# Two token blocks run the merge, output and query stages ahead of the expert gathers; three run them among the gathers

**Trace summary.** The page is one execution under the profiler, slowest core; times in us unless marked ns, Lnnn a source line. Parts: engine busy times, 40 slices in busy tenths (PEclk is TensorE's granted clock), DMA queues, the critical chain, the costliest instruction groups (busy, mean ns, idle before and its releaser), DMA issues. The chain is left out here.

```text
span 7384.3 us, 54543 instructions
## 1 busy us (share of the span) xinstructions
PE 4684.8 (63%) x17745; PEld 2642.6 (36%) x17745; DVE 4318.9 (58%) x8379; ACT 1230.2 (17%) x2468; POOL 3117.2 (42%) x2796
## 2 busy tenths in 40 slices
PE   7898968887080807080888989688870817171616
PEld 4785555434030303030347855554340303020202
DVE  2552273006879787878325422720078797989773
ACT  3421331001010101010134213310010101010101
POOL 0000020000777777877600000200007777777776
PEclk8999978999595959595989999899985959595859
DMA  3001100140999999999930011001419999999998
GB/s 131 23 0 46 46 0 35 52 160 29 359 381 366 376 352 379 343 370 351 370 119 14 0 46 46 0 35 52 160 36 372 381 370 379 369 375 375 362 344 332
DMA packets 470594, 1538.84 MB, mean 208 GB/s; under 512 B 46572, under 2 KB 59010, under 8 KB 470194
## 3 DMA queue, kind: packets, MB, share of 16 engines
q0 software_dynamic: 368640, 1342.34, 48.3%
q1 hardware_dynamic: 101730, 193.75, 7.4%
HBM read 1524.90 MB, written 13.63 MB: 208 GB/s over the span
## 5 line engine op out<-in xcount | busy, mean ns | idle before, releaser
L1031 PE MATMUL ps<-slab,arena 128*128 128x512 f32 x1600 | 763.0, 618 | 1873.9 <-DMA slab<-in_peer_v,peer_idxs 1688.0
L1031 PEld LDWEIGHTS ps<-slab,arena 128*128 128x128 f32 x1600 | 292.8, 194 | 2340.7 <-DMA slab<-in_peer_v,peer_idxs 1876.7
L1988 POOL DMA_INDIRECT slab<-in_peer_u,peer_idxs x640 | 737.3, 1152 | 761.0 <-DVEq L1827 566.6
L1853 DVE CUSTOM_DVE_ANT_0 slab<-slab,arena 128x1024 f32<-128x1024 f32 x640 | 776.5, 1226 | 104.3 <-DMA slab<-in_peer_u,peer_idxs 87.6
L1988 POOL DMA_INDIRECT slab<-in_peer_v,peer_idxs x640 | 683.0, 1067 | 195.1 <-issue 167.1
L624 PE MATMUL ps<-hT,slab 128*128 128x512 f32 (+1 forms) x2560 | 712.8, 440 | 7.0 <-DVE arena L1452 5.2
L1359 ACT ACTIVATE arena<-consts,arena 128x128 f32<-128x128 f32 x800 | 313.7, 400 | 1278.1 <-PE ps L1031 1273.8
L1853 DVE CUSTOM_DVE_ANT_0 hT<-hT,arena 128x1024 f32<-128x1024 f32 x400 | 486.2, 1224 | 53.8 <-DMA hT<-in_peer_u,peer_idxs 42.5
L1031 PE MATMUL ps<-hT,arena 128*128 128x512 f32 x960 | 450.8, 605 | 103.5 <-DMA hT<-in_peer_v,peer_idxs 96.5
L624 PEld LDWEIGHTS ps<-hT,slab 128*128 128x128 f32 x2560 | 395.7, 193 | 323.5 <-issue 322.8
L1988 POOL DMA_INDIRECT hT<-in_peer_u,peer_idxs x400 | 458.6, 1146 | 121.9 <-issue 121.9
(11 more groups left out here) (303 smaller groups left out, 8408.1 us busy)
## 6 DMA issues: line engine op xcount, KB each, us to landing
slab<-in_w_in SPq DMA_DIRECT2D x38, 2048.0 KB, 7.8
slab<-in_ada_w SPq DMA_DIRECT2D x24, 2048.0 KB, 9.1
slab<-in_w_branch SPq DMA_DIRECT2D x12, 1024.0 KB, 6.9
arena<-x_scratch SPq DMA_DIRECT2D x4, 2560.0 KB, 11.0
slab<-in_peer_u,peer_idxs POOLq DMA_INDIRECT x640, 6.3
slab<-in_peer_v,peer_idxs POOLq DMA_INDIRECT x640, 6.4
slab<-in_w_out SPq DMA_DIRECT2D x4, 2048.0 KB, 8.0
slab<-in_peer_wq SPq DMA_DIRECT2D x4, 2048.0 KB, 7.8
```

The source lines that it names most:

```text
L1031: last = mm(ps[4 + half][:, :], diag[i % DIAGS], ring[j % RING][:, 512 * half:512 * half + 512], start=(i == 0), stop=(j == PE_SLOTS[-1]))
L1853: v.tensor_tensor_reduce(out=ring[j % RING], in0=ring[j % RING], in1=PK["h"], scale=1.0, scalar=0.0, op0=ALU.mult, op1=ALU.add, accum_out= ...
L1988: g_.indirect_dma_start(out=ring[s], out_offset=None, in_=rows_of, in_offset=bass.IndirectOffsetOnAxis(ap=PKU["idxs"][:, n * SLOTS + j:n * ...
```

**Starting point.**

| | before |
|---|---|
| time, median of 3 runs | 7380.62 us (7364.11 to 7393.68) |
| the profiled execution | 7386.57 us, span 7384.3 us |
| busy, share of the span | TensorE 63%, VectorE 58%, GpSimd 42%, ScalarE 17% |
| DMA moved | 1538.84 MB, of it 1342.34 MB by the gathers' queue |

**Computes.**

```python
def _token_mix(h, p, lb, rot, s0):
    ...
    o_hg = _rmsnorm(o_hg, p['branch_norm_w'][2]) * jax.nn.silu(heads(hg_g))
    branches = jnp.stack([o_dn, o_rt, o_hg], 2).reshape(b, t, 3, MIX_W).astype(dt)
    proj_b = jnp.einsum('btnm,nmd->btnd', branches, p['w_branch'])
    gates = jax.nn.sigmoid(merge.astype(f32).reshape(b, t, 3, D_MODEL)).astype(dt)
    mixed = jnp.sum(gates * proj_b, axis=2)
    return mixed @ p['w_out'], (f_dn, f_rt, f_hg)

def _peer(h, wq, subkeys, u_tab, v_tab):
    b, t, d = h.shape
    blocks = h.reshape(-1, PEER_BLOCK, d)

    def block(xb):
        qry = (xb @ wq).reshape(PEER_BLOCK, R_HEADS, 2, HALF_KEY)
        s = jnp.einsum('prsk,snk->prsn', qry, subkeys).astype(jnp.float32)
        s1, i1 = lax.top_k(s[:, :, 0], PEER_TOPK)
        s2, i2 = lax.top_k(s[:, :, 1], PEER_TOPK)
        cand_s = (s1[..., :, None] + s2[..., None, :]).reshape(PEER_BLOCK, R_HEADS, PEER_TOPK * PEER_TOPK)
        cand_i = (i1[..., :, None] * N_KEYS + i2[..., None, :]).reshape(PEER_BLOCK, R_HEADS, PEER_TOPK * PEER_TOPK)
        top_s, top_pos = lax.top_k(cand_s, PEER_TOPK)
        idx = jnp.take_along_axis(cand_i, top_pos, axis=-1)
        gate = jax.nn.softmax(top_s, axis=-1).astype(xb.dtype)
        u = jnp.take(u_tab, idx, axis=0)
        act = jax.nn.gelu(jnp.einsum('prkd,pd->prk', u, xb))
        v = jnp.take(v_tab, idx, axis=0)
        return jnp.einsum('prk,prkd->pd', gate * act, v)

    return lax.map(block, blocks).reshape(b, t, d)

def _layer(x, cond, p, lb, rot, s0):
    mod = jax.nn.silu(cond) @ p['ada_w'] + p['ada_b']
    sh1, sc1, g1, sh2, sc2, g2 = jnp.split(mod[:, None, :], 6, axis=-1)
    h = x * (1.0 + sc1) + sh1
    mix, finals = _token_mix(h, p, lb, rot, s0)
    x = _layernorm(ALPHA * x + g1 * mix, p['ln_g'][0], p['ln_b'][0])
    h = x * (1.0 + sc2) + sh2
    ffn = _peer(h, p['peer_wq'], p['peer_subkeys'], p['peer_u'], p['peer_v'])
    x = _layernorm(ALPHA * x + g2 * ffn, p['ln_g'][1], p['ln_b'][1])
    return x, finals
```

**Patch.** The five blocks form two groups: A is blocks 3 and 4, B is blocks 0, 1 and 2. The modulation rows are computed ahead of the merge, stored to DRAM and read back spread over the partitions. Group A then runs merge (256 columns), output and query stages. Its first block is routed for two heads on VectorE, and the gathers start; each head's gathers wait for that head's routing alone. The other six heads and the 24 merge steps of group B (384 columns) are interleaved with the first block's dot products, and group B's output and query stages with those of the second block. The merge, branch, output and query weights are loaded once for each group. While the blocks of A gather, the ring has 8 buffers, for the blocks of B 21. The last steps of a block (gate, residual, layer norm) are interleaved with the next block's dot products; the token block is read from and written to DRAM by itself. In extract (`...` marks what is left out):

```diff
+        for g in GRP:
+            first, part = (0, "a") if g == "A" else (1, "b")
+            for i in range(6):
+                hf, m = divmod(i, 3)
+                declare(("merge", g, m, hf), "in", C_MERGE + m * D + hf * 512, f"s{(first + i) % 2}")
+                declare(("branch", g, m, hf), ("branch", m), hf * 512, f"{part}{i % 2}", H)
...
             for hf in (0, 1):
...
+                declare(("out", g, hf), "out", hf * 512, f"s{(first + hf) % 2}")
+            for hf in (0, 1):
+                declare(("wq", g, hf), "wq", hf * 512, (("a", "s0") if g == "A" else ("s1", "s0"))[hf])
...
         ring = []
-        for tile in (slab[:, :, :, :].rearrange("p a k n -> p (a k n)"), hT[:, :, :].rearrange("p k t -> p (k t)"),
-                     mod_row[:, :, :].rearrange("p a n -> p (a n)"), states[:, :, :, :].rearrange("p m d n -> p (m d n)")):
+        for tile in (states[:, :, :, :].rearrange("p m d n -> p (m d n)"), mod_row[:, :, :].rearrange("p a n -> p (a n)"),
+                     arena[:, RING_AT:RING_AT + 4 * D], slab[:, :, :, :].rearrange("p a k n -> p (a k n)"),
+                     hT[:, :, :].rearrange("p k t -> p (k t)")):
             ring += [tile[:, at:at + D] for at in range(0, tile.shape[1], D)]
-        ring = ring[:RING]
-        assert len(ring) == RING and STEP % RING == 0
+        assert len(ring) == len(gathered)
+        RING_A = 8
+        slot_of, held_before, times_in = {}, {}, {}
+        in_slot, filled = {}, [0] * len(ring)
+        for e in range(NB):
+            for table in (0, 1):
+                for j in range(SLOTS):
+                    k = (2 * e + table) * SLOTS + j
+                    s = k % RING_A if group_of(e) == "A" else (k + RING_A - 4 * SLOTS) % len(ring)
+                    slot_of[e, table, j], held_before[e, table, j] = s, in_slot.get(s)
+                    in_slot[s] = (e, table, j)
+                    filled[s] += 1
+                    times_in[e, table, j] = filled[s]
 
...
+            def late_rows():
+
+                for j in range(4, 12):
+                    need_slab(pe, ("mod", j // 2, j % 2))
+                    if j >= 8:
+                        w(mods2.dve, ("row", j - 4))
+                    for k in range(KC):
+                        last = mm(ps[4 + j % 4][0:GROUPS, :], condT[:, GROUPS * k:GROUPS * k + GROUPS],
+                                  slab_at(("mod", j // 2, j % 2))[:, k, :], start=(k == 0), stop=(k == KC - 1))
+                    mods2.pe.mark(last, ("mrow", j))
 
...
-                            merge.pe.mark(last, ("pb", i))
...
+                def merge_step(g, i):
+
+                    st, t0, tn = merge[g], COL0[g], COLS[g]
+                    hf, m, c = i // 12, i // 4 % 3, i % 4
+                    if c == 0:
+                        need_slab(pe, ("merge", g, m, hf))
+                    if i >= 2:
+                        w(st.act, ("sig", i - 2))
+                    for k in range(KC):
+                        last = mm(ps[i % 2][:, 0:tn], slab_at(("merge", g, m, hf))[:, k, c * P:(c + 1) * P], hT[:, k, t0:t0 + tn],
+                                  start=(k == 0), stop=(k == KC - 1))
+                    st.pe.mark(last, ("gate", i))
+                    if c == 0:
+                        need_slab(pe, ("branch", g, m, hf))
+                    if i >= 2:
+                        w(st.dve, ("gp", i - 2))
+                    for k in range(H):
+                        last = mm(ps[2 + i % 2][:, 0:tn], slab_at(("branch", g, m, hf))[:, k, c * P:(c + 1) * P],
+                                  BT[g][:, m * H + k, :], start=(k == 0), stop=(k == H - 1))
+                    st.pe.mark(last, ("pb", i))
+
+                def residual(g):
+
+                    st, before = resid[g], None
+                    st.pe.begin()
+                    for i, b in enumerate(BLOCKS[g]):
+                        for hf in (0, 1):
+                            if i == 0:
+                                need_slab(pe, ("out", g, hf))
+                            else:
+                                w(st.dve, ("mix", b - 1, hf))
+                            for k in range(KC):
+                                last = mm(ps[2 + hf][:, :], MIXT[g][:, k, i * P:(i + 1) * P], slab_at(("out", g, hf))[:, k, :],
+                                          start=(k == 0), stop=(k == KC - 1))
+                            st.pe.mark(last, ("mix", b, hf))
+                        if i:
+                            to_features(st, b - 1, before, HT[g][:, i - 1, :])
+                            before = b - 1
+                    to_features(st, BLOCKS[g][-1], before, HT[g][:, len(BLOCKS[g]) - 1, :])
+                    st.join(pe)
+
...
+                def queries(g):
+
+                    st, t0, tn = peq[g], COL0[g], COLS[g]
+                    st.pe.begin()
+                    if g == "A":
+                        pe.wait_ge(params_loaded, 112)
+                        st.pe.mark(nc.tensor.transpose(ps[2][:, 0:P], rows[:, :], C["ident"]), "keysT")
+                    for i in range(8):
+                        if i % 4 == 0:
+                            need_slab(pe, ("wq", g, i // 4))
+                        if i >= 2:
+                            w(st.act, ("raw", i - 2))
                         for k in range(KC):
-                            last = mm(ps[2 + hf][:, :], MIXT[:, k, b * P:(b + 1) * P], slab_at(("out", hf))[:, k, :], start=(k == 0), stop=(k == KC - 1))
-                        resid.pe.mark(last, ("mix", b, hf))
-                    if b >= 1:
-                        to_features(resid, b - 1)
-                to_features(resid, NB - 1)
-                resid.join(pe)
-
-
-                peq.pe.begin()
-                pe.wait_ge(params_loaded, 112)
...
-                    products(peq, ("wq", q), [("p", 4 * q + c) for c in range(4)], 4 * q, free_pq)
-                first_scores(R_HEADS - 1)
-                peq.join(pe)
-
-
-                def pek_turn(st, n):
-                    st.pe.begin()
-                    for r in range(R_HEADS if st is pek else 0):
-                        w(pek.act, ("qst", r // 4))
-                        last = mm(ps[r // 2][:, 256 * (r % 2):256 * (r % 2) + 256], PK["qst"][:, r, :], PK["keys"][:, :], start=True, stop=True)
-                        pek.pe.mark(last, ("s", r))
+                            last = mm(ps[i % 2][:, 0:tn], slab_at(("wq", g, i // 4))[:, k, (i % 4) * P:(i % 4 + 1) * P], hT[:, k, t0:t0 + tn],
...
+
+                def add_rows(e):
+
+                    if e:
+                        w(ex[e - 1].dve, ("ffn", 1))
                     for i, j in enumerate(PE_SLOTS):
-                        pe.wait_ge(diag_ready, added(n, j))
-                        pe.wait_ge(gathered[j % RING], landed(l, n, 1, j))
+                        pe.wait_ge(diag_ready, added(e, j))
+                        need_row(pe, l, e, 1, j)
                         for half in (0, 1):
-                            last = mm(ps[4 + half][:, :], diag[i % DIAGS], ring[j % RING][:, 512 * half:512 * half + 512],
+                            last = mm(ps[4 + half][:, :], diag[i % DIAGS], row(e, 1, j)[:, 512 * half:512 * half + 512],
                                       start=(i == 0), stop=(j == PE_SLOTS[-1]))
                         last.then_inc(rows_added, 1)
-                for n in range(NS):
-                    pek_turn(pek, n)
-                    turn_over(pek, pe, "pe", "act", ("pe", "dve"))
-                pek_turn(pel, NS)
-                pel.join(pe)
+
+                merge["A"].pe.begin()
+                for i in range(24):
+                    merge_step("A", i)
+                merge["A"].join(pe)
+                residual("A")
+                queries("A")
+
+                ex[0].pe.begin()
+                next_scores(0, 0)
+                merge["B"].pe.begin()
+                for i in range(24):
+                    merge_step("B", i)
+                    if i == 14:
+                        next_scores(0, 1)
+                merge["B"].join(pe)
+                add_rows(0)
+
+                ex[1].pe.begin()
+                residual("B")
...
+                def routing(e, first, last):
+
+                    for r in range(first, last):
+                        if e == 0:
+                            dve.wait_ge(scored, r + 1)
+                        for step in range(ROUTE_STEPS):
+                            route_step(e, r, step)
+                            yield
+
...
+                def dots(e, aside, steps_at, gate_at):
...
+                        if j in gate_at:
+                            gate_step(e, gate_at.index(j))
+                        need_row(dve, l, e, 0, j)
+                        v.tensor_tensor_reduce(out=row(e, 0, j), in0=row(e, 0, j), in1=h_block(e), scale=1.0, scalar=0.0, op0=ALU.mult,
...
-                    w(st.act, "gelu")
-                    dk.mark(tt(PK["coef"], PK["gel"], PK["gate"], ALU.mult), "coef")
```

(189 more changed lines are left out.)

647 lines of the change are left out of this document (362 added, 285 removed).

**Estimate beforehand.** The prediction took DMA to bound the gathers and TensorE's merge, then GpSimd's waits, the stretch ahead. 345 us saved less 95 us growth gave 250 us a layer, 500 in two: 6880 us, range 6760 to 7030, chance of faster 0.94.

**Effect.** The edit saved 8.8% of the run time.

The changed kernel takes 6728.43 us (median, 6721.14 to 6732.45) against 7373.19 us: a ratio of 0.912 (95% interval 0.910 to 0.914), 645 us less. The profiled execution took 6727.06 us, its span is 6725.2 us.

A forecast was written before the change was run, and what follows sets the result against it.

The forecast's parts named there:

- The stretch ahead of the gathers, 345 us a layer shorter: From merge to first gather, each layer: about 640 us falls to 295 us as only group A's stages stay there.
- each estimated stage: Group A ahead of the gathers: merge 135 us with waits, modulation rows 70, output 50, queries and one routed head 40.
- The first block's dot phase, 250 us instead of 185: First gathering block: VectorE's 157 us of dots, 75 of routing six heads and 12 of merge make some 250 us.
- The second block's dot phase, 20 us longer: Second gathering block's dot products: the residual work moved there adds about 20 us.
- The ring of 8 buffers costs a little: Group A's two blocks: gathering through only eight buffers costs a little in both; no separate figure given.
- The slower way that the prediction named: Group A's four phases turn latency-bound, 2.25 us a row: growth over 400 us a layer, about 7500 us; slower's chance 0.04.
- The other three blocks unchanged: Group B's gathers: the prediction names no change in their own rate, so they add nothing to its growth.
- a growth of 95 us: All gathers of a layer: longer dot phases, the small ring and weights loaded twice together add 95 us.
- the rate of 363 GB/s as a limit of DMA: Gathers, about 1850 us: they run at 0.96 of the DMA engines and 363 GB/s.

**Why the direction was right and the gain too small.**

The kernel became 645 us faster, 8.8%; 500 us were predicted, and 6728 us lies under the range of 6760 to 7030. The main cause is that the merge, output and query stages of three of the five token blocks left the stretch in which DMA had nothing to gather, and run beside the first two blocks' gathers. With these stages put back ahead of the gathers, the kernel took 7131.84 us instead of 6728.43: 403 of the 645 us. With the merge alone put back it took 7038.72 us. That the gain was larger than predicted has two sources: the stretch ahead of the gathers shrank by 34 us a layer more than predicted, and the gathers grew by 42 to 49 us a layer less.

The gathers of a block come in two phases of 128: the dot phase (rows of `u`, dot products on VectorE) and the sum phase (rows of `v`). The prediction's steps, one by one:

- *The stretch ahead of the gathers, 345 us a layer shorter.* Right in mechanism, measured 379 and 380 us. The first two blocks take 262 us from the end of the mixers to the first gather, where 295 were predicted: each estimated stage was 6 to 13 us shorter (modulation rows 57 for 70, merge 129 for 135, output 43 for 50, queries 33 for 40). Routing one head was counted ahead of the first gather, but ends within the query products. Before, the same stages took 649 us, and the mixers ended 8 us earlier.
- *The first block's dot phase, 250 us instead of 185.* Measured 245. VectorE sets it, but narrowly: with six heads' routing taken out it fell to 228 us only, not to the 190 expected. GpSimd then no longer waited for VectorE, and its issues, its part of the merge and the pauses between them filled the 228 us. The prediction had left GpSimd out of this phase. That the weights loaded twice cost nothing there was not tried by itself.
- *The second block's dot phase, 20 us longer.* Measured 38 to 39. Put ahead of the gathers, output and queries of the three blocks took 104 us and shortened this phase by 48.
- *The ring of 8 buffers costs a little.* The two sum phases grew by 12 and 1 us in layer 1, 9 and 1 in layer 2; the size of this ring was not varied. The slower way that the prediction named, 2.25 us for each of the first two blocks' 512 rows, did not come: they took 834 us in layer 1, 1.63 us each.
- *The other three blocks unchanged.* This is the step that failed, by 60 to 67 us a layer. The prediction summed a growth of 95 us; its own terms measured 113 us, but it put these blocks at nothing, without a reason: it took the rate of 363 GB/s as a limit of DMA, and asked only what the change adds to the gathers, not what it does to the blocks whose schedule it also rewrites. Their six phases fell from 1101 to 1034 us (layer 2: 1098 to 1038), so that the gathers grew by 46 to 53 us in all. With these blocks as before, the time would by estimate have been 120 to 134 us longer, about 6855 us.

What set the rate of these blocks was GpSimd's issue, and the rows of the kernel before show it: 1280 issues keep GpSimd busy for 1433 us of layer 1's gathers, 1.12 us each, and with pauses of 0.30 us between them that is the whole 1822 us. The prediction read an issue of 1.19 us beside a row every 1.45 us as slack and left out the pause. In the last three blocks GpSimd waited for no buffer, before or after; the pauses stayed at 39 us a phase, and the issues of layer 1's six phases fell from 868 to 801 us, which is the 67 us. The issue is long or short by the dots: most issues that begin during a dot end 0.81 us after that dot's end, and with VectorE idle it takes 0.94 us.

Why the issues became shorter took two steps. The longer ring, my first theory, is not it: with 16 buffers instead of 21 the kernel took 6722.25 us. The end of a block, spread among the next block's dots, is: put back ahead of them it cost 69 us (6797.52), and their dot phases returned from 174 to 176 us to 180 to 197, close to the 182 to 199 before. In that order VectorE works off the landed rows back to back, 1.145 us a dot, and GpSimd's issue takes 1.99 us, so one gather leaves for two dots. With VectorE then made to wait for the end of each dot, 1.38 us apart, each dot had its issue of 1.07 us, and the phases were 176 to 178 us, the whole 6743.4 us. So DMA's rate alone was not the limit: the changed kernel reaches 414 GB/s in a steady piece of a dot phase, where the kernel before had 363 with DMA's share at 0.99 all the same.

The Trainium skill's page "SBUF — State Buffer", section "Who interferes with whom", says that a VectorE instruction with two SBUF inputs contends with a GpSimd instruction that reads SBUF, and that the later one blocks until the first ends. The traces agree: the dot has two such inputs and the issue reads its index list, and an issue that began 0.05 us after a dot ended 0.8 us after the dot's end, 1.99 us in all, while the dot kept its 1.22 us. That it is this read was not tried by itself.

Not settled: putting the block ends back returned 62 of the 67 us in layer 1, but only 28 of the 60 in layer 2, and no run shows where the rest of layer 2 comes from. The 33 us a layer on the estimated stages are several small terms, read from the trace and not tried one by one. The 265 us by which the kernel with all three stages put back still beats the one before are given by stage in the traces (modulation rows, merge waits, the split routing, the block ends); of these only the block ends were undone alone, and that in the changed kernel.

**What to carry to other kernels.**

A serial stage ahead of a DMA-bound one can be split by data: run the smallest part that lets the transfers start, and the rest beside them, even if its weights are then loaded twice; what it costs is read from the engines that the two share, here VectorE and, 15 us under it, GpSimd. Sum not only what such a change adds to the overlapped stretch, but also how it reorders that stretch. Where GpSimd issues the transfers, add up its issues and the pauses between them before a rate is put down to DMA, whose share stood at 0.99 at 363 and at 390 GB/s alike, and look at the duration of its issues beside VectorE's instructions: dot products that follow each other without a gap can starve the transfers that feed them.

**What the runs showed of the hardware.**

The issue of an indirect DMA of 128 rows on GpSimd takes 0.94 us with VectorE idle, with a pause of 0.30 us before the next. One that begins during a VectorE dot product mostly ends 0.81 us after that dot's end: it takes 0.94 to 0.98 us when it meets the end of the dot, and up to 1.99 us when dots follow each other every 1.145 us. Slowing VectorE to 1.38 us a dot took 54 us off the kernel whose block ends ran ahead of the dots (6797.52 to 6743.4 us). DMA's share of busy time stood at 0.99 while it moved 363 and 390 GB/s, and at 1.03 with 414: it did not show how much room was left.
